# Wide experts of a mixture-of-experts kernel: 128 tokens in the narrow form plus 32 in fp32 on column quarters

## The chip, the cores and the metric

The kernel runs on one core of one Trainium2 chip. The metric is the device time of one launch in microseconds (us). The core has a matrix engine (TensorE, PE in the profile, with its weight loads shown apart as PEld), a vector engine (VectorE, DVE), an activation engine (ScalarE, ACT), GpSimd (POOL), SyncE (SP), and 16 DMA engines.

## The reference, cut to what matters

1024 tokens of width 1024 pass a mixer (pooling heads and attention heads, untouched by the change), then an expert layer and a final norm:

```
logits = h2 @ w_router + b_router ; top 4 of 32 experts per token, softmax gates
for each expert e, its tokens xb:
    a = xb @ w_up[e] + b_up[e]            # 1024 -> 2048
    hidden = min(a_glu, 7) * sigmoid(1.702 * min(a_glu, 7)) * (clip(a_lin, -7, 7) + 1)
    y = (hidden @ w_down[e] + b_down[e]) * gate     # 1024 -> 1024, added to the token's row
```

All of it is float32. Each expert has 12 MB of weights (w_up 8 MB, w_down 4 MB). The 4096 assignments give 128 tokens per expert in the mean: some experts have at most 128 tokens, others more.

## The kernel before, in words

**Items.** An item is one expert with up to 160 tokens. A table built on the chip puts every item into one of four classes by its token count, `WIDTHS = (128, 136, 152, 160)`, narrow ones first. For these inputs there are 32 items: 16 narrow, then 8 of 136, 7 of 152 and 1 of 160. Every engine runs the same loops over the items (`by_width`, L1212): narrow items, the last narrow one (whose successor is wide, `blocks` = 2), then one loop for each wider class.

**Narrow item** (`narrow`, L2142 on PE, L1860 on DVE). A float32 product is made of three products of fp32r numbers: x and each weight are split into a rounded part and a rest. 128 token rows are the stationary operand, the weights move, 512 columns at a time: for each of 8 row pieces of w_up, 4 banks times (x rounded, x rest on the rounded weights; x rounded on the weights' rest), that is 96 products (L2150) and 4 for the bias; for w_down 48 (L2231, L2238) and 2 (L2258). ACT writes the rounded weights piece by piece into five slots (`round_piece`, L1481, order `SLOT`), DVE overwrites the raw weights in place with the rest (`piece_rest`, L1829). The activation is in row form: sigmoid on ACT (L1518), three operations on DVE (L1843, L1848, L1851), then four PE transposes for each half (L2213). The next item's x is transposed in the middle of the item (`x_narrow`, L2136) and split by ACT (L1499, L1502) and DVE (L1823, L1826).

**Wide item** (`item`, L2276 on PE, L1912 on DVE). The up product is native float32: weights stationary (128x128), x moving with w = 136, 152 or 160 columns, 128 weight tiles, each two instructions in the profile (L2089). Nothing of w_up is rounded. Activations are in column form with a bias table `bup`. The down product takes 128 tokens in the split form (L2125, L2126, L2132, `split_down`), and the other tokens (up to 32) in native float32 as a stationary 128x32 operand on four quarters of the array's columns: quarter j takes 256 of the 1024 output columns and writes partitions 32j to 32j+31 of one bank (`rest_product`, L2093):

```
for j in range(4):
    c, n = 4 + j // 2, 256 * (j % 2)
    last = pe.matmul(psum[1][32 * j:32 * j + 32, 0:256], hid[:, k, P:], raw[c][:, k, n:n + 256],
                     start=(k == 0), stop=False)
```

**What sets the order.** The order on each engine is written out by hand; semaphores join the engines. SP loads the next item's six 2 MB chunks as soon as the current item has used each (`next_chunks`, L1267; s_pd counts the chunks used). POOL gathers the next item's token rows (L1341) and adds the result rows to memory (L1365). DVE finds the next item's row indices (L1754, L1758, L1764, L1766), PE helps with small products (`index_product`, L2055: 8 products, or 16 when `blocks` is 2). At the end the last item's rows are added on the chip, and 1024 rows are normed and stored (L1943 on DVE).

Of the kernel before, what the change touches and what calls it, by code (L numbers as in the profile page):

```python
# [25 lines left out]
F32 = mybir.dt.float32  # L26
F32R = mybir.dt.float32r
# [30 lines left out]
WIDTHS = (128, 136, 152, SLOTS)  # L58
# [29 lines left out]
def build(nc, x, g_mix, w_in, b_forget, w_pool, pool_scale, w_out, g_ffn, w_router, b_router,  # L88
          w_up, b_up, w_down, b_down, g_final, ident_in, out):
    ctx = ExitStack()  # L90
    with ctx:
# [44 lines left out]
        def item_chunk(e, c):  # L136

            w, c0 = (w_up, (0, D, CW, D + CW)[c]) if c < 4 else (w_down, (c - 4) * CW)
            return w[0, bass.ds(e, 1), :, c0:c0 + CW].rearrange("e (k p) n -> p (e k) n", p=P)

        def narrow_chunk(e, c):
# [946 lines left out]
        bup = m.take("b_up_t", [P, 2 * KT, NE], F32)  # L1088
# [19 lines left out]
        N_CLS, N_ROW = 6, 21  # L1108
# [4 lines left out]
        xs_at = m.at  # L1113
        xh = m.take("x_rounded", [P, U_PIECES, P], F32R)
        xl = m.take("x_rest", [P, U_PIECES, P], F32R)
        xg = m.take("xg", [P, KT, SLOTS], F32, at=xs_at)
        gl_at = m.at
        gl = m.take("glu", [P, 4, SLOTS], F32)
        sg_at = m.at
        sg = m.take("glu_sigmoid", [P, 4, SLOTS], F32)  # L1120
        ln_at = m.at
        ln_ = m.take("lin", [P, 4, SLOTS], F32)
        tm_at = m.at
        tm = m.take("glu_lin", [P, 4, SLOTS], F32)
        sgr = m.take("sigmoid_rows", [P, 512], F32, at=sg_at)
        lnr = m.take("lin_rows", [P, 512], F32, at=ln_at)
        hdr = [m.take(f"hidden_rows{p}", [P, 512], F32, at=a) for p, a in enumerate((tm_at, gl_at))]
        hid = m.take("hidden", [P, KT, SLOTS], F32)
# [3 lines left out]
        whi = [m.take(f"w_down_rounded{i}", [P, KT, CW], F32R) for i in range(2)]  # L1132
# [30 lines left out]
        BLK = (P, SLOTS - P)  # L1163
# [8 lines left out]
        s_xe = [sem("xg_even_done"), sem("xg_odd_done")]  # L1172
# [30 lines left out]
        GLU = (0, 2)  # L1203

        with nc.Block() as block:
            def class_ends(eng):
                return [eng.value_load(nit[0:1, c:c + 1], min_val=c + 2, max_val=MAX_ITEMS) for c in range(NCLS)]

            def last_item(eng):
                return eng.value_load(nit[0:1, NCLS:NCLS + 1], min_val=NCLS - 1, max_val=MAX_ITEMS)  # L1210

            def by_width(eng, ends, narrow, item):  # L1212

                last_narrow = eng.value_load(nit[0:1, NCLS + 1:], min_val=1, max_val=MAX_ITEMS)
                with eng.Fori(0, last_narrow) as i:
                    narrow(i, 1)
                with eng.Fori(last_narrow, ends[0]) as i:
                    narrow(i, 2)
                for w, first, last in zip(WIDTHS[1:], ends, ends[1:]):
                    with eng.Fori(first, last) as i:  # L1220
                        item(i, w, 2)

            def before_last(eng, i, w, n_items):

                return eng.If(i + 1 < n_items) if w == WIDTHS[-1] else nullcontext()

            def x_evac(eng, i, parity, blocks=2):

                for r in range(parity, 4, 2):
                    eng.wait_ge(s_xt, 4 * i + r + 1)  # L1230
                    for b in range(blocks):
                        dst = xg[:, 2 * r:2 * r + 2, b * P:b * P + BLK[b]]
                        src = psum[4 + r][:, 2 * b * P:2 * (b + 1) * P].rearrange("p (k t) -> p k t", k=2)[:, :, 0:BLK[b]]
                        if parity == 0:
                            last = eng.activation(dst, src, ACT.Copy)
                        else:
                            last = eng.tensor_copy(dst, src)  # L1237
                    last.then_inc(s_xe[parity], 1)

            @block.sync  # L1240
            def _(sp):
# [18 lines left out]
                for c in range(NCH):  # L1260
                    if c == 1:
                        n_items = sp.value_load(nit[0:1, NCLS - 1:NCLS], min_val=NE, max_val=MAX_ITEMS)
                        last_narrow = sp.value_load(nit[0:1, NCLS + 1:], min_val=1, max_val=MAX_ITEMS)
                        sp.wait_ge(s_rw[0], 16)
                    sp.dma_start(rows_of(raw[c], 2 if c < 4 else 4), narrow_chunk(e0, c)).then_inc(s_raw[c], 16)

                def next_chunks(i, narrow):  # L1267
                    e = sp.value_load(tab[0:1, bass.ds(i + 1, 1)], min_val=0, max_val=NE - 1)
                    for c in range(NCH):
                        sp.wait_ge(s_pd, i * NCH + (c + 1))  # L1270
                        if narrow:
                            sp.dma_start(rows_of(raw[c], 2 if c < 4 else 4), narrow_chunk(e, c)).then_inc(s_raw[c], 16)
                        else:
                            sp.dma_start(raw[c][:], item_chunk(e, c)).then_inc(s_raw[c], 16)

                with sp.Fori(0, last_narrow) as i:
                    next_chunks(i, True)
                with sp.Fori(last_narrow, n_items - 1) as i:
                    next_chunks(i, False)
# [13 lines left out]
            def _(pool):  # L1293
# [55 lines left out]
                pool.memset(hid[:, :, P:], 0.0).then_inc(s_zy, 1)  # L1349
                pool.memset(yr[1][:], 0.0).then_inc(s_zy, 1)  # L1350
                pool.memset(sel[:, :, SLOTS:], 0.0).then_inc(s_zy, 1)
                pool.wait_ge(s_zy, 3)
                pool.memset(rows[1][32:64, :], 0.0).then_inc(s_zy, 1)
                pool.wait_ge(s_zy, 4)
                pool.memset(rows[1][64:P, :], 0.0).then_inc(s_zy, 1)
# [959 lines left out]
```

## Time and profile before

| | |
|---|---|
| median of 3 runs | 1937.14 us (1936.47 to 1938.91) |
| the profiled execution's own time | 1937.01 us |
| its span (first to last instruction) | 1935.2 us |
| mean granted PE clock | 0.98 |
| PE busy | 96% of the span |
| DVE busy | 60% |
| ACT busy | 46% |
| DMA read and written | 266 GB/s over the span |

Times in rows are us from the start of the span. A row of the timeline has the start and length of a run of like instructions on one engine; the next start minus this start is what the run took, since a matmul's shown end overlaps its successor. "128*32" is a stationary operand of 128 rows and 32 columns, "128x256" the moving one. Matmuls of native fp32 appear as two instructions each.

### The profile page before, as it was taken

How to read it: one execution, taken by the hardware profiler on the slowest of the kernel's cores; microseconds unless marked ns; L12 is line 12 of the kernel's file. 1: busy time of each engine (PE TensorE's matmuls, PEld its weight loads, DVE VectorE, ACT ScalarE, POOL GpSimd, SP SyncE). 2: the span in 40 equal slices, each digit the busy share in tenths (PEclk: the TensorE clock that was granted, in tenths of full speed). 3: DMA queues.
4: the chain of work that ended last, by engine and by line, in shares of the span. 5: the costliest groups of instructions: out<-in, count | busy, mean ns of one | idle time of the engine just before them, and what ended most of it. 6: DMA issues, size and time to landing. Idle time of an engine off the chain costs nothing.

```text
span 1935.2 us, 33255 instructions
## 1 busy us (share of the span) xinstructions
PE 1854.1 (96%) x12118; PEld 1564.2 (81%) x12118; DVE 1159.7 (60%) x1693; ACT 884.0 (46%) x1212; POOL 254.2 (13%) x214
## 2 busy tenths in 40 slices
PE   7999988899599999999999999999999999999995
PEld 6777767688478888888888788888888889998884
DVE  5343356423799999999999844444444434344446
ACT  4312356422677777777777623333333222232234
POOL 0000000000211221221222111111111111111100
PEclk9999989999699999999999999999999999999998
DMA  5223863232699999999999978888888888777773
GB/s 197 72 82 135 249 146 78 64 120 98 256 407 387 365 375 358 372 370 356 376 367 354 370 255 283 283 283 283 283 283 284 285 285 281 255 277 260 263 255 146
DMA packets 176249, 507.86 MB, mean 262 GB/s; under 512 B 13704, under 2 KB 14344, under 8 KB 159746
## 3 DMA queue, kind: packets, MB, share of 16 engines
q1 hardware_dynamic: 159074, 457.65, 64.4%
q0 software_dynamic: 16000, 47.31, 8.6%
q10 hardware_dynamic: 1120, 2.16, 0.4%
q8 instruction: 35, 0.57, 0.1%
q14 instruction: 20, 0.16, 0.0%
HBM read 469.29 MB, written 46.33 MB: 266 GB/s over the span
## 4 chain that ended last, share of the span: by engine, by line
PE 75%; DVE 2%; DMA 2%; issue 1%; ACT 0%; SPq 0%; DVEq 0%; POOL 0%; ACTq 0%; POOLq 0%
PE ps L2089 26%; PE ps L2150 18%; PE ps L2231 6%; PE ps L2238 3%; PE ps L2125 3%; PE ps L2132 3%; PE ps L2099 3%; PE ps L2126 3%; PE ps L2071 2%; PE ps L1982 2%; PE ps L1984 1%; PE ps L1983 1%; DMA weights<-in_w_up 1%; PE ps L2213 1%; PE ps L2138 1%
## 5 line engine op out<-in xcount | busy, mean ns | idle before, releaser
L2089 PE MATMUL ps<-xg,weights 128*128 128x136 f32 (+2 forms) x4096 | 511.4, 287 | 2.6 <-DVE xg L1237 0.8
L2089 PEld LDWEIGHTS ps<-xg,weights 128*128 128x128 f32 x4096 | 505.1, 190 | 9.1 <-issue 9.1
L1835 DVE TENSOR_TENSOR weights_r<-weights,w_rounded 128x2048 fp32r<-128x2048 f32 x192 | 432.4, 2286 | 4.1 <-ACT w_rounded L1491 3.8
L1491 ACT ACTIVATE w_rounded<-weights 128x2048 fp32r<-128x2048 f32 x192 | 359.4, 1920 | 57.7 <-DVE weights_r L1835 30.0
L1365 POOL DMA_INDIRECT acc_d<-y_rows,row_index_now x62 | 111.8, 1803 | 804.5 <-ACT y_rows L1475 438.5
L1783 DVE TENSOR_TENSOR weights_r<-weights,w_down_rounded 128x1024 fp32r<-128x1024 f32 x128 | 148.1, 1219 | 28.4 <-PE ps L2103 28.4
L1341 POOL DMA_INDIRECT xg_rows<-h2g_d,row_index_next x64 | 108.0, 1688 | 339.1 <-DVE row_index_next L1766 205.5
L2150 PE MATMUL ps<-w_rounded,x_rounded 128*128 128x512 f32 x512 | 151.1, 397 | 0.0
L2150 PE MATMUL ps<-w_rounded,x_rest 128*128 128x512 f32 x512 | 148.7, 392 | 0.0
L1797 DVE TENSOR_SCALAR glu<-ps,b_up_t 128x136 f32<-128x136 f32 (+2 forms) x128 | 38.2, 361 | 178.0 <-PE ps L2089 178.0
L2150 PE MATMUL ps<-weights_r,x_rounded 128*128 128x512 f32 x512 | 129.9, 396 | 0.0
L1456 ACT ACTIVATE glu_sigmoid<-glu 128x544 f32<-128x544 f32 (+2 forms) x32 | 21.9, 685 | 229.4 <-DVE glu L1797 229.4
L1447 ACT ACTIVATE w_down_rounded<-weights 128x1024 fp32r<-128x1024 f32 x128 | 124.2, 1042 | 0.0
L2150 PEld LDWEIGHTS ps<-weights_r,x_rounded 128*128 128x128 f32 x512 | 96.2, 188 | 22.6
L2150 PEld LDWEIGHTS ps<-w_rounded,x_rest 128*128 128x128 f32 x512 | 96.7, 189 | 21.4
L2125 PE MATMUL ps<-w_down_rounded,hidden_r 128*128 128x512 f32 x256 | 113.4, 443 | 0.3 <-DVE hidden_rest L1789 0.3
L2150 PEld LDWEIGHTS ps<-w_rounded,x_rounded 128*128 128x128 f32 x512 | 95.5, 189 | 20.8
L1802 DVE TENSOR_SCALAR lin<-ps,b_up_t 128x136 f32<-128x136 f32 (+2 forms) x128 | 38.2, 361 | 112.1 <-PE ps L2089 111.2
L2126 PE MATMUL ps<-w_down_rounded,hidden_rest 128*128 128x512 f32 x256 | 100.6, 393 | 0.0
L1451 ACT ACTIVATE hidden_r<-hidden 128x512 fp32r<-128x512 f32 x32 | 20.2, 631 | 168.3 <-DVE hidden L1811 168.3
L680 PE MATMUL ps<-h_t_r,weights_r 128*128 128x512 f32 x192 | 77.8, 405 | 0.0
L681 PE MATMUL ps<-h_t_rest,weights_r 128*128 128x512 f32 x192 | 76.2, 397 | 0.0
(313 smaller groups left out, 2880.7 us busy)
## 6 DMA issues: line engine op xcount, KB each, us to landing
weights<-in_w_up SPq DMA_DIRECT2D x128, 2048.0 KB, 10.2
weights<-in_w_down SPq DMA_DIRECT2D x64, 2048.0 KB, 15.1
weights<-in_w_in SPq DMA_DIRECT2D x3, 2048.0 KB, 8.3
xt<-in_x SPq DMA_DIRECT2D x8, 512.0 KB, 4.1
qk_d<-stage_rounded SPq DMA_DIRECT2D x16, 256.0 KB, 2.5
qk_d<-stage_rest SPq DMA_DIRECT2D x16, 256.0 KB, 2.9
q_stack<-qk_d SPq DMA_DIRECT2D x16, 256.0 KB
k_stack<-qk_d SPq DMA_DIRECT2D x16, 256.0 KB
```

Source lines behind the costliest of these rows:

```text
L680: pe.matmul(o, w(k), hT_r[:, k, tok], start=(k == 0), stop=False)
L1341: pool.indirect_dma_start(out=rows[b][0:BLK[b], :], out_offset=None, in_=h2g_d, in_offset=bass.IndirectOffsetOnAxis(ap=ixn[0:BLK[b], b:b + ...
L1365: pool.indirect_dma_start(out=acc_d, out_offset=bass.IndirectOffsetOnAxis(ap=ixc[0:BLK[b], b:b + 1], axis=0), in_=yr[b][0:BLK[b], :], in_o ...
L1447: act.activation(quarter(whi[c - 4], q), quarter(raw[c], q), ACT.Copy).then_inc(s_wa, 1)
L1491: ins = act.activation(wh[SLOT[j]][:], src, ACT.Copy)
L1783: dve.tensor_tensor(quarter(raw_r[c], q), quarter(raw[c], q), quarter(whi[c - 4], q).bitcast(F32), ALU.subtract).then_inc(s_wb, 1)
L1835: ins = dve.tensor_tensor(piece_of(raw_r, j)[1], piece_of(raw, j)[1], wh[SLOT[j]][:].bitcast(F32), ALU.subtract)
L2089: last = pe.matmul(o, raw[c][:, k, t * P:(t + 1) * P], xg[:, k, 0:w], start=(k == 0), stop=(k == KT - 1))
L2125: pe.matmul(psum[2 * (c % 2)][:], uh[:, k, :], whi[c - 4][:, k, :], start=(k == 0), stop=False)
L2126: pe.matmul(psum[2 * (c % 2)][:], ul[:, k, :], whi[c - 4][:, k, :], start=False, stop=False)
L2150: return pe.matmul(psum[bank][:], x, w, start=start, stop=stop)
L2231: last = pe.matmul(psum[2 * half][:], u[:, k, :], w, start=(u is uh and k == 0), stop=False)
```

## The change

Wide items (all above 128 tokens) become one class. A wide item is a narrow item for its first 128 tokens, and a remainder of 32 slots runs beside it in native fp32 on the column quarters, for the up product too (quarter j takes columns 256j to 256j+255 of both halves, 512 in all, in bank 7). The remainder reads the raw fp32 weights, so DVE may write a piece's rest into them only after it (`rem_used`). The bias table `bup`, the column-form activations, `whi`, `xg` and the per-tile layout of the weight chunks go away; all items load their chunks by rows.

```diff
-WIDTHS = (128, 136, 152, SLOTS)
+WIDTHS = (128, SLOTS)
+REM = SLOTS - 128
+RC = D // 4
...
+                with eng.Fori(ends[0], last) as i:
+                    item(i, True, 2)
+                with eng.Fori(last, ends[1]) as i:
+                    item(i, True, 0)
...
+                    def up_rem(x, w, start=False, stop=False):
+                        for j, columns in enumerate(quarters(w)):
+                            last = pe.matmul(psum[7][REM * j:REM * j + REM, :].rearrange("p (a n) -> p a n", a=2), x, columns,
+                                             start=start, stop=stop)
+                        return last
+
+                    def up_rem_pair(c):
+
+                        if not wide:
+                            return
+                        pe.wait_ge(s_raw[c], 16 * i + 16)
+                        if c == 0:
+                            pe.wait_ge(s_xe[0], 3 * i + 3)
+                            pe.wait_ge(s_ye, 4 * i + 1)
+                            up_rem(selu[:, 0:REM].bitcast(F32), tb_r[:].bitcast(F32), start=True)
+                        for k in (2 * c, 2 * c + 1):
+                            last = up_rem(x_rem[:, k, :], piece_of(raw, k)[1], stop=(k == KT - 1))
+                        last.then_inc(s_up, 1)
```

The order on PE in a wide item (+ marks what a narrow item has not): bias and pieces 0, 1 of banks 1, 3 / + remainder of pieces 0, 1 with its bias / bias and pieces 0, 1 of banks 0, 2 / + remainder of pieces 2, 3 / rests 0, 1 / index product / rounded 2, 3 / + remainder of 4, 5 / rests 2, 3 / + remainder of 6, 7 / rounded 4, 5; rounded 6, 7 and rests 4 to 7 of banks 2, 0 / + two transposes of the remainder's hidden rows / rounded 6, 7 and rests of banks 3, 1 / + the remainder's down product and bias / transposes of hidden half 0 / transposes of the next x / down pair 0 / + eight transposes of the next remainder / down pair 1 and the rest as before.

```diff
+                def x_rem_transposes():
+                    for k in range(KT):
+                        last = pe.transpose(psum[6][:, RC + REM * k:RC + REM * (k + 1)], rows[1][0:REM, k * P:(k + 1) * P],
+                                            ident[0:REM, 0:REM])
+                    last.then_inc(s_xt, 1)
...
+                    if wide:
+                        pe.wait_ge(s_hf, 3 * i + 2)
+                        for t in range(2):
+                            last = pe.transpose(psum[7][:, t * P:(t + 1) * P], hd_rem[:, t * P:(t + 1) * P], ident[:])
+                        last.then_inc(s_up, 1)
...
+                    def down_rem(u, w, start=False, stop=False):
+                        for j in range(4):
+                            last = pe.matmul(psum[7][REM * j:REM * j + REM, RC:], u, w[:, RC * j:RC * j + RC], start=start, stop=stop)
+                        return last
```

On ACT a wide item has the narrow order with `sigmoid_rem` (256 columns) after `round_piece` 9, `hidden_rem_copy` after the first sigmoid, a copy of the next remainder's x, and `y_rem` (four copies of 256 columns). On DVE:

```diff
+                def rem_used(i, j):
+
+                    dve.wait_ge(s_up, 12 * i + (1 + j // 2 if j < U_PIECES else 9 + (j - U_PIECES) // 2))
...
+                    for j in range(0 if wide else AHEAD, 4):
+                        if wide:
+                            rem_used(i, j)
+                        piece_rest(i, j)
...
+                    if wide:
+                        hidden_rem(i)
+                        lin_rows(i, 0, wide)
+                        hidden_rows(i, 0, wide)
+                        lin_rows(i, 1, wide)
+                        hidden_rows(i, 1, wide)
+                        hidden_t_rest(i, 0, wide)
+                        rem_used(i, U_PIECES)
+                        piece_rest(i, U_PIECES)
+                        piece_rest(i, U_PIECES + 1)
+                        hidden_t_rest(i, 1, wide)
+                        rem_used(i, U_PIECES + 2)
+                        piece_rest(i, U_PIECES + 2)
+                        piece_rest(i, U_PIECES + 3)
```

`hidden_rem` is three operations on 128x256. The last narrow item now transposes the next x in its middle, as the others do, and no longer at its end. In the dispatch (the item table) the class dimension is 2 instead of 4, one addition goes, and the 16 transposes and two copies of the bias table go.

## Rows read from the trace of the kernel before

**Rows 1.** The page: busy time, and the chain that ended last

```profile
PE 1854.1 (96%) x12118; PEld 1564.2 (81%) x12118; DVE 1159.7 (60%) x1693; ACT 884.0 (46%) x1212; POOL 254.2 (13%) x214
...
PE 75%; DVE 2%; DMA 2%; issue 1%; ACT 0%; SPq 0%; DVEq 0%; POOL 0%; ACTq 0%; POOLq 0%
```

**Rows 2.** Two stretches (narrow, wide): length, PE, PEld, DVE, ACT, POOL busy, clock, DMA

```profile
560.00:1080.00 520.00, 519.52 (x2451) 421.26 (x2451) 494.87 (x422) 383.51 (x339) 121.56 (x58) 1.00 0.96 370
1128.00:1830.00 702.00, 700.37 (x5767) 624.78 (x5767) 311.77 (x648) 204.88 (x336) 77.06 (x56) 1.00 0.79 273
```

**Rows 3.** Timeline of PE: index products of neighbouring narrow and wide items

```profile
821.11 0.35 PE L2059 MATMUL ps<-token_id,select 128*128 128x2 bf16 x8
...
858.09 0.35 PE L2059 MATMUL ps<-token_id,select 128*128 128x2 bf16 x8
...
1321.97 0.54 PE L2059 MATMUL ps<-token_id,select 128*128 128x2 bf16 x16
1322.38 0.83 PE L2089 MATMUL ps<-xg,weights 128*128 128x136 f32 x5
```

**Rows 4.** Timeline of PE: first and last wide item begin; last narrow item's middle and end

```profile
1098.52 0.70 PE L2231 MATMUL ps<-w_rounded,hidden_r 128*128 128x512 f32 x2 [0.91 <-ACT hidden_r L1522]
...
1110.63 1.91 PE L2071 MATMUL ps<-ident,xg_rows 128*128 128x128 f32 x16
1113.37 15.09 PE L2089 MATMUL ps<-xg,weights 128*128 128x136 f32 x128 [0.83 <-DVE xg L1237]
1128.30 0.54 PE L2059 MATMUL ps<-token_id,select 128*128 128x2 bf16 x16
...
1863.83 35.04 PE L2089 MATMUL ps<-xg,weights 128*128 128x160 f32 x256
```

**Rows 5.** Timeline of PE: a narrow item's transposes and what surrounds them

```profile
838.02 0.60 PE L2213 MATMUL ps<-ident,hidden_rows 128*128 128x128 f32 x4
838.45 1.05 PE L2138 MATMUL ps<-ident,xg_rows 128*128 128x128 f32 x8
839.52 1.16 PE L2231 MATMUL ps<-w_rounded,hidden_r 128*128 128x512 f32 x4
```

**Rows 6.** Timeline of PE: the quarter products of a wide item and their neighbours

```profile
1533.79 0.81 PE L2089 MATMUL ps<-xg,weights 128*128 128x152 f32 x5
1534.53 1.93 PE L2099 MATMUL ps<-weights,hidden 128*32 128x256 f32 x32
1536.39 0.44 PE L2071 MATMUL ps<-ident,xg_rows 128*128 128x128 f32 x2
...
1542.04 1.93 PE L2099 MATMUL ps<-weights,hidden 128*32 128x256 f32 x32
1543.79 0.61 PE L2103 MATMUL ps<-bias_table,expert_select 128*32 128x256 f32 x8
1544.33 0.50 PE L2125 MATMUL ps<-w_down_rounded,hidden_r 128*128 128x512 f32 x1
1544.67 0.40 PE L2126 MATMUL ps<-w_down_rounded,hidden_rest 128*128 128x512 f32 x1
```

**Rows 7.** Groups by form: ACT and DVE steps that wide items will use

```profile
L1491 ACT ACTIVATE w_rounded<-weights 128x2048 fp32r<-128x2048 f32 x192 | 359.4, 1920 | 57.7 <-DVE weights_r L1835 30.0 <-PE ps L2150 14.3 <-DMA weights<-in_w_up 6.5
L1510 ACT ACTIVATE expert_select<-expert_rows_down 128x128 fp32r x16 | 4.6, 289 | 0.0
L1531 ACT ACTIVATE y_rows<-ps,gate_now 128x256 f32<-128x256 f32 x64 | 25.1, 476 | 38.1 <-PE ps L2258 38.1
L1843 DVE TENSOR_SCALAR lin_rows<-ps 128x512 f32<-128x512 f32 x32 | 22.0, 686 | 1.1
```

**Rows 8.** Timeline of DVE: rests of pieces, the handover, the final rows, the item table

```profile
854.63 4.50 DVE L1835 TENSOR_TENSOR weights_r<-weights,w_rounded 128x2048 fp32r<-128x2048 f32 x2
...
1911.67 0.15 DVE L1945 RECIPROCAL final_small<-final_small 128x1 f32<-128x1 f32 x1
...
495.02 0.41 DVE L1696 TENSOR_TENSOR items_after<-iota_item,to_item 32x256 f32<-32x256 f32 x1
```

More of the change, by code:

```diff
@@ L1270, in next_chunks @@
                         sp.wait_ge(s_pd, i * NCH + (c + 1))
[L1271 to L1279, printed above, removed]
+                        sp.dma_start(rows_of(raw[c], 2 if c < 4 else 4), item_chunk(e, c)).then_inc(s_raw[c], 16)
+                with sp.Fori(0, n_items - 1) as i:
+                    next_chunks(i)
                 last = last_item(sp)
@@ L1533, in y_narrow, with item @@
                             if q == 0:
-                                last.then_inc(s_ye, 2)
+                                last.then_inc(s_ye, 1 if wide and half == 0 else 2)
                         last.then_inc(s_eva, 1)
-                def narrow(i, blocks):
-                    if blocks == 2:
-                        act.wait_ge(s_zy, 5)
+                def item(i, wide, blocks):
+                    if blocks == 2 and not wide:
+                        act.wait_ge(s_zy, 2)
                     for j in range(AHEAD, U_PIECES + 1):
@@ new lines, in hidden_rows @@
+                def hidden_rows(i, part, wide):
+                    both = 2 if part == 0 and not wide else 1
+                    dve.wait_ge(s_evd, 3 * i + part + 2)
+                    dve.wait_ge(s_sg, 3 * i + part + 2)
+                    dve.scalar_tensor_tensor(out=hdr[part][:], in0=psum[part][:], scalar=LIMIT, in1=lnr[:],
+                                             op0=ALU.min, op1=ALU.mult).then_inc(s_tm, both)
+                    dve.wait_ge(s_tm, 3 * i + part + 2)
+                    dve.scalar_tensor_tensor(out=hdr[part][:], in0=sgr[:], scalar=s7[:], in1=hdr[part][:],
+                                             op0=ALU.min, op1=ALU.mult).then_inc(s_hf, both)
@@ L2139, in x_narrow, with quarters, item @@
                         if k % 4 == 3:
-                            last.then_inc(s_xt, 2)
-                def narrow(i, blocks):
-                    if blocks == 2:
-                        pe.wait_ge(s_zy, 5)
+                            last.then_inc(s_xt, 1 if k < 4 else 3 - blocks)
+                def x_rem_transposes():
[3 more added lines that the diff above has]
+                    last.then_inc(s_xt, 1)
+                def quarters(w):
+                    return [w.rearrange("p (a n) -> p a n", a=2)[:, :, RC * j:RC * j + RC] for j in range(4)]
+                def item(i, wide, blocks):
+                    if blocks == 2 and not wide:
+                        pe.wait_ge(s_zy, 2)
                     def n_of(bank):
@@ L2198, in narrow @@
                             last = up_rest(k, bank)
+                        last.then_inc(s_up, 5 if bank == 2 and not wide else 1)
+                    if wide:
+                        pe.wait_ge(s_hf, 3 * i + 2)
+                        for t in range(2):
+                            last = pe.transpose(psum[7][:, t * P:(t + 1) * P], hd_rem[:, t * P:(t + 1) * P], ident[:])
                         last.then_inc(s_up, 1)
@@ L2203, in narrow @@
                         last = up_rest(k, 3)
-                    last.then_inc(s_up, 1)
+                    last.then_inc(s_up, 1 if wide else 2)
                     for k in range(4, KT):
@@ L2258, in narrow @@
                         pe.matmul(psum[2 * half][:], selx[:], tb_r[:, half * 512:half * 512 + 512], start=False,
-                                  stop=True).then_inc(s_rd, 1)
-                    if blocks == 2:
-                        x_rows_ready(i + 1)
-                        for k in range(KT):
-                            x_transpose(k)
+                                  stop=True).then_inc(s_rd, 2 if half == 0 and not wide else 1)
                 pe.sem_inc(s_ip, 1)
```

484 lines of the change are left out of this document (156 added, 328 removed).

## The prediction

> **What bounds the kernel now.** I read the page first: PE is busy 96% of the span and is 75% of the chain that ended last [rows 1]. That average covers two kinds of item, so I took the stretches next [rows 2]. In both PE has no gap and the full clock (granted 1.00). In the narrow stretch DVE (494.87 of 520) and the DMA engines (share 0.96) are nearly full too; in the wide one DVE works 312 of 702 us and ACT 205, so PE alone sets the time. The change is thus priced in PE time per wide item, with a look at what the other engines, now used more, may hold up.
>
> **The period now.** The index product comes once per item at a fixed place. Narrow: 858.09 - 821.11 = 36.98 us [rows 3]. Wide: the first begins at 1113.37, the sixteenth at 1863.83 [rows 4], so 15 periods took 750.46, 50.03 each, a mean over 136, 152 and 160 columns. A wide item of the new form must stay near 50.0 to break even.
>
> **The new period, step by step.** The base is the narrow item, all of it PE work: 36.98. As a check, the transposes take 838.45 - 838.02 = 0.43 for a half of the hidden rows, twice, and 839.52 - 838.45 = 1.07 for x [rows 5], the index product 0.2; the remaining 34.85 over 150 products is 0.232 each, back to back. Added:
> 1. Second index block: 16 products take 1322.38 - 1321.97 = 0.41 [rows 3], 8 half of it: +0.20.
> 2. Remainder's down product with bias: 9 x 4 quarters x 2 instructions = 72 of 256 columns. The undisturbed run takes (1543.79 - 1542.04) / 32 = 0.0547 each [rows 6], so the four quarters do run side by side: +3.94.
> 3. Remainder's up product with bias: 72 instructions of 512 columns. None is in the trace. Bounds: 0.1067 each, if only the columns stream (four side by side at 2.4 GHz, two cycles per column and instruction, the pace that item 2's row shows less its 0.0014), and 0.109, twice item 2. I take 0.108: +7.77.
> 4. Entering and leaving the quarters. Five L2089 before it take 0.74 where their usual pace (14.93 / 128 = 0.117 for 136 columns, so 0.130 for 152) gives 0.65: +0.09. The first run of 32 takes 1.86 instead of 1.75: +0.11. The first normal product after it takes 1544.67 - 1544.33 = 0.34 instead of 0.23: +0.11 [rows 4, 6]. That is 0.31 per visit. There are five visits (four in the up part, one in the down part): +1.55.
> 5. Two transposes of the remainder's hidden rows: four take 0.43 [rows 5], so 0.2, and 0.1 for the slower start after them: +0.30.
> 6. Eight transposes of 32 rows for the next remainder. Not in the trace. Eight of 128 rows take 1.07 [rows 5]; these load as many columns but stream a quarter. Bounds 0.25 and 1.3 (a change of array form on top). The nearest row is 1.07, so +0.90.
> 7. A wait before step 5. From the end of rounded piece 4, PE has 24 products, 5.6 us, until it needs the hidden rows. Against it stands a chain: piece 8 takes slot 0, which piece 4 frees, so ACT starts then: 1.85 (mean 1.92, a little of which the next one overlaps), two selects 0.4, piece 9 1.85, sigmoid of 256 columns 0.4 (a copy of 256 is 0.48, less the overlap), then three DVE steps of 256 columns at 0.42 each (0.69 for 512) 1.3, handovers 0.5 [rows 7]: 6.3. PE waits 0.7 (bounds 0 and 1.5).
>
> Sum: 36.98 + 0.20 + 3.94 + 7.77 + 1.55 + 0.30 + 0.90 + 0.70 = 52.34.
>
> **What lies beside it.** ACT and DVE go from light to moderate: twelve roundings at 1.92 are 23 us, twelve rests at 2.25 [rows 8] 27 us, of 52. But they no longer run ahead freely. Rests 0, 1 start only after the first remainder visit; PE needs rest 0 some 4.5 us later (10 products 2.3, the second visit 2.0) and rest 1 after 0.9 more; they are ready after about 2.6 and 4.8: hidden, with 0.5 to spare. Rests 4 to 7 take 9.0 from the third visit; PE needs the last after 36 products (8.5) and one visit (2.0): 1 us to spare. At the end, DVE starts half 1 of the hidden rest when PE begins the last 34 products (7.9); the half itself 0.6, rests 10 and 11 4.4, five gate copies 0.7, first half of x 0.7, handovers 1.0: 7.4. Also covered, barely; if these slip, about 1 us per item appears. The raw chunks are loaded much earlier than needed: 12.6 MB of weights in 52 us is less than the 370 GB/s of the narrow stretch [rows 2]. SP's and POOL's queues keep their order, and a gather or a scatter has half an item of cover.
>
> **A rule weighed.** Step 6 goes by a row of 128-row transposes. The Trainium skill (TensorEngine Tiling (Array Packing), Instruction Overhead) gives each matmul a floor of about 60 cycles; by that alone eight transposes of 32 columns would cost 0.2 us, an estimate, and the sum would be 51.6 per item. No row here shows such a transpose.
>
> **Ends.** The last narrow item now transposes x in its middle, where PE already waited 0.91 for ACT [rows 4], so it costs nothing there; it adds the eight remainder transposes (0.9). The wide part can begin at 1110.63 + 0.9 = 1111.5 instead of 1113.37: -1.8. In the item table, three operations on 32x256 (0.41 each [rows 8]) halve their elements, about -0.14 each, a reduction loses 0.15 and an addition and a small step go: -0.8 on the chain to the first item. The bias table's transposes and copies lie beside the first gather: nothing. In the last item DVE begins the final rows at 1911.67 [rows 8], 47.8 after its start; in the new form it is free after rest 11, at about 49.4: +1.6. From there the end is the same.
>
> **The sum.** 15 x (52.34 - 50.03) = +34.6; -1.8 - 0.8 + 1.6 = -1.0; in all +33.6 us on the profiled execution's own 1937.0 (span 1935.2, 1.8 around it), which lies 0.1 under the median. Forecast: **1970.5 us**, slower by 1.7%.
>
> **The rivals.**
> - *As summed* (0.75). Between its own bounds (steps 6 and 7 at 0.25 and 0.3, or at 1.3 and 1.2 with 0.5 more for visits) the period is 51.3 to 53.7: 1955 to 1991.
> - *The visits are free* (0.08). The products of 512 columns are long enough to cover entering and leaving, the short transposes stream fast, and ACT keeps up. For it: the measured 0.31 is for short products. Against it: each visit must let its last four run out, and these are longer. Period 36.98 + 0.20 + 3.94 + 7.77 + 0.30 + 0.25 = 49.4; 15 x -0.6 - 1.6 = -11: 1926, faster. It decides where steps 4, 6 and 7 together cost under 0.9 per item instead of 3.15.
> - *Leaving costs more with 512 columns* (0.10). PE drains before it changes form: after 256 columns leaving cost 0.11 to 0.21 more [rows 6]; if a whole group of four must end before anything else enters, it is 0.43 for 512 columns, +0.22 to +0.4 in each of four visits, and two more changes for the 32-row transposes: +1.5 per item, period 53.8: 1993. The Trainium skill (TensorEngine Tiling (Array Packing), Key Properties) says: "Mode switching requires drain"; the 0.31 of rows 6 agrees that it is not free.
> - *In-place rests arrive late* (0.06). If the spare 0.5 to 1 us of the DVE chain is an illusion (slower reads of PSUM, a late slot on ACT), PE waits twice more per item, 1 to 2 us: 1985 to 2000.
> - *The quarters don't run side by side at 512 columns* (0.01). Step 3 would be 31 us and the time beyond 2300. The runs of 32 [rows 6] speak against it.
>
> **How the numbers follow.** Forecast and range come from the first case: 1970.5. The range 1955 to 1990 leaves out the free visits and most of the last two cases. A measurement can tell a change of about 0.2% (4 us) from none; within 4 us of 1937 the period would be 49.8 to 50.4, between the first two cases: 0.03. Faster: most of the second case, 0.06. Slower: 0.91.
>
> **What would show it.** In the profile after: index products of wide items 52.3 apart; runs of 16 and 24 quarter instructions of 512 columns at 0.108 (1.73 for 16); visits 0.3 longer than that; a wait of 0.7 on DVE's hidden rows before two transposes; eight short transposes in 0.9; narrow items at 36.97 still; the wide part starting near 1110.7. A period of 50 or less would make the forecast wrong, and so would PE waits that I have not named, on weights_r or x_rest.

## The result, and the profile after

Over four runs each, the changed kernel takes 1966.35 us (median; 1961.87 to 1968.88) and the kernel before 1938.03 (1936.47 to 1940.46): a ratio of 1.014, 95% interval [1.0127, 1.0152]. It is slower by 1.4%. The prediction was slower, 1970.5 us in a range of 1955 to 1990.

The profiled execution after has an own time of 1961.87 us and a span of 1959.5. From the page, busy time and the chain that ended last:

```profile
PE 1874.2 (96%) x10918; PEld 1397.8 (71%) x10918; DVE 1400.7 (71%) x1545; ACT 1130.9 (58%) x1324; POOL 245.2 (13%) x209
...
PE 71%; ACT 3%; DVE 2%; DMA 2%; issue 1%; ACTq 1%; POOL 0%; SPq 0%; DVEq 0%; POOLq 0%
```

Against [rows 1], PE's share is as it was. It has 1200 instructions fewer and 20 us more of work. DVE went from 60% to 71%, ACT from 46% to 58%. The two stretches (columns as in [rows 2]; the wide one has other ends, because the wide part begins and ends elsewhere):

```profile
560.00:1080.00 520.00, 518.73 (x2451) 420.75 (x2451) 493.88 (x422) 382.62 (x338) 119.40 (x56) 1.00 0.96 370
1120.00:1820.00 700.00, 693.14 (x4528) 463.02 (x4531) 500.92 (x497) 402.09 (x414) 67.09 (x54) 1.00 0.74 263
```

The narrow stretch has not moved. In the wide one DVE and ACT do much more than in [rows 2], and PE now stands for 7 of 700 us, where it stood for under 2. The clock is full in both. The view of waits names what PE stands for (us in total, times, the longest):

```profile
PE ps L2070 <- DVE hidden_rem L1765: 6.9, 14, 0.5
```

One whole wide item on PE, from one index product (L1959) to the next. L1992 is the up product of the 128 tokens and L2119 the rounded part of their down product. A visit is a stay in the column quarters: L1999 is one of the remainder's up product, L2091 the one of its down product. L2070 and L1976 are the transposes of the remainder's hidden rows and of its x. The columns are start, time to the end of the last, engine, line, operation, tiles, form, count, and the idle time before with its releaser:

```profile
1429.62 0.55 PE L1959 MATMUL ps<-token_id,select 128*128 128x2 bf16 x16
1430.04 1.17 PE L1992 MATMUL ps<-w_rounded,x_rounded 128*128 128x512 f32 x4
...
1433.86 1.92 PE L1999 MATMUL ps<-weights,x_rem 128*32 128x512 f32 x16
1435.71 2.13 PE L1992 MATMUL ps<-weights_r,x_rounded 128*128 128x512 f32 x8
1437.77 1.93 PE L1999 MATMUL ps<-weights,x_rem 128*32 128x512 f32 x16
...
1445.28 2.03 PE L1992 MATMUL ps<-weights_r,x_rounded 128*128 128x512 f32 x8
1447.80 0.44 PE L2070 MATMUL ps<-ident,hidden_rem 128*128 128x128 f32 x2 [0.49 <-DVE hidden_rem L1765]
1447.99 0.71 PE L1992 MATMUL ps<-w_rounded,x_rounded 128*128 128x512 f32 x2
...
1451.89 3.66 PE L2091 MATMUL ps<-weights,hidden_rem_t 128*32 128x256 f32 x64
1455.37 0.61 PE L2091 MATMUL ps<-bias_table,expert_select 128*32 128x256 f32 x8
1455.92 0.66 PE L2086 MATMUL ps<-ident,hidden_rows 128*128 128x128 f32 x4
...
1458.36 1.09 PE L2119 MATMUL ps<-w_rounded,hidden_rest 128*128 128x512 f32 x4
1459.38 0.68 PE L1976 MATMUL ps<-ident,xg_rows 32*128 32x32 f32 x8
1459.99 1.19 PE L2119 MATMUL ps<-w_rounded,hidden_r 128*128 128x512 f32 x4
1461.02 1.10 PE L2119 MATMUL ps<-w_rounded,hidden_rest 128*128 128x512 f32 x4
...
1472.68 1.06 PE L1999 MATMUL ps<-bias_table,expert_select_up 128*32 128x512 f32 x8
1473.57 1.90 PE L1999 MATMUL ps<-weights,x_rem 128*32 128x512 f32 x16
1475.40 0.72 PE L1992 MATMUL ps<-bias_table,expert_select_up 128*128 128x512 f32 x2
...
1477.91 1.92 PE L1999 MATMUL ps<-weights,x_rem 128*32 128x512 f32 x16
1479.76 2.13 PE L1992 MATMUL ps<-weights_r,x_rounded 128*128 128x512 f32 x8
1481.73 0.55 PE L1959 MATMUL ps<-token_id,select 128*128 128x2 bf16 x16
```

Read it by differences of starts, not by the printed times: matmuls overlap at their ends. The period is 1481.73 - 1429.62 = 52.11 us. A visit of 16 takes 1435.71 - 1433.86 = 1.85; the products on its two sides each lose about a tenth of a microsecond against their usual pace (the last eight before the index product take 1481.73 - 1479.76 = 1.97, and 1.87 where no visit stands beside them).

Where the wide part begins and where its last item begins:

```profile
1105.59 0.63 PE L1992 MATMUL ps<-bias_table,expert_select_up 128*128 128x512 f32 x2
...
1887.05 0.63 PE L1992 MATMUL ps<-bias_table,expert_select_up 128*128 128x512 f32 x2
```

Fifteen periods are 1887.05 - 1105.59 = 781.46, 52.10 each; with [rows 4] they were 750.46. So the periods bring +31.0 us. The last item and the end take 1959.5 - 1887.05 = 72.4, against 1935.2 - 1863.83 = 71.4: +1.1. The first wide item begins 7.8 us earlier (1105.59 for 1113.37): 1.5 of this lies between the first item's index product and the first wide item (609.2 us for 610.7), 6.3 ahead of that index product (496.41 for 502.72). The sum, +24.3, is the difference of the spans. The 6.3 are chance for the greater part, some 4.4 of them: in the eight profiled runs of variants of the changed kernel below, whose part before the experts is the same code as here, that index product comes at 498.5 to 503.4, at 500.8 in the mean, and here at 496.41. The profiled execution of after is also the fastest of its four runs. The medians differ by 28.3, which agrees with 24.3 and the 4.4.

### The profile page after: what moved, and what is told of

It is laid out like the page before. It is cut to its first block, busy times and chain, and to the rows that moved or that the text cites. A ratio compares the mean times of both kernels' runs of the same rounds, so it can differ in the third digit from the quotient of the medians.

```text
span 1959.5 us, 31467 instructions
## 1 busy us (share of the span) xinstructions
PE 1874.2 (96%) x10918; PEld 1397.8 (71%) x10918; DVE 1400.7 (71%) x1545; ACT 1130.9 (58%) x1324; POOL 245.2 (13%) x209
## 3 DMA queue, kind: packets, MB, share of 16 engines
q10 hardware_dynamic: 1120, 2.16, 0.3%
## 4 chain that ended last, share of the span: by engine, by line
PE 71%; ACT 3%; DVE 2%; DMA 2%; issue 1%; ACTq 1%; POOL 0%; SPq 0%; DVEq 0%; POOLq 0%
PE ps L1992 33%; PE ps L2119 12%; PE ps L1999 7%; PE ps L2126 6%; PE ps L2091 3%; PE ps L2086 2%; ACT w_rounded L1424 2%; PE ps L1970 1%; PE ps L1886 1%; PE ps L1888 1%; PE ps L1887 1%; DMA xg_rows<-h2g_d,row_index_next 1%; PE ps L2148 1%; ACT final_dump L1515 1%; PE ps L1976 0%
## 5 line engine op out<-in xcount | busy, mean ns | idle before, releaser
L1737 DVE TENSOR_TENSOR weights_r<-weights,w_rounded 128x2048 fp32r<-128x2048 f32 x384 | 860.4, 2284 | 118.6 <-PE ps L1999 114.4
L1424 ACT ACTIVATE w_rounded<-weights 128x2048 fp32r<-128x2048 f32 x384 | 720.5, 1919 | 254.3 <-PE ps L1992 162.8
L1992 PE MATMUL ps<-w_rounded,x_rounded 128*128 128x512 f32 x1024 | 304.8, 399 | 0.0
L1992 PE MATMUL ps<-w_rounded,x_rest 128*128 128x512 f32 x1024 | 297.4, 392 | 0.0
L1992 PE MATMUL ps<-weights_r,x_rounded 128*128 128x512 f32 x1024 | 263.1, 399 | 0.0
L1992 PEld LDWEIGHTS ps<-weights_r,x_rounded 128*128 128x128 f32 x1024 | 189.8, 188 | 69.5 <-issue 26.8
L1992 PEld LDWEIGHTS ps<-w_rounded,x_rounded 128*128 128x128 f32 x1024 | 188.0, 188 | 52.3 <-issue 13.4
L1992 PEld LDWEIGHTS ps<-w_rounded,x_rest 128*128 128x128 f32 x1024 | 192.8, 188 | 43.2
L2119 PE MATMUL ps<-w_rounded,hidden_r 128*128 128x512 f32 x512 | 143.2, 401 | 1.8 <-ACT hidden_r L1465 1.4
L2119 PE MATMUL ps<-w_rounded,hidden_rest 128*128 128x512 f32 x512 | 139.3, 394 | 0.0
L2126 PE MATMUL ps<-weights_r,hidden_r 128*128 128x512 f32 x512 | 137.6, 401 | 0.0
L1999 PE MATMUL ps<-weights,x_rem 128*32 128x512 f32 x1024 | 122.8, 597 | 0.0
L2119 PEld LDWEIGHTS ps<-w_rounded,hidden_rest 128*128 128x128 f32 x512 | 96.0, 188 | 22.7
L2119 PEld LDWEIGHTS ps<-w_rounded,hidden_r 128*128 128x128 f32 x512 | 92.4, 188 | 24.9 <-issue 4.5
```

Source lines behind the costliest of these rows:

```text
L1424: ins = act.activation(wh[SLOT[j]][:], src, ACT.Copy)
L1737: ins = dve.tensor_tensor(piece_of(raw_r, j)[1], piece_of(raw, j)[1], wh[SLOT[j]][:].bitcast(F32), ALU.subtract)
L1992: return pe.matmul(psum[bank][:], x, w, start=start, stop=stop)
L1999: last = pe.matmul(psum[7][REM * j:REM * j + REM, :].rearrange("p (a n) -> p a n", a=2), x, columns, start=start, stop=stop)
L2119: last = pe.matmul(psum[2 * half][:], u[:, k, :], w, start=(u is uh and k == 0), stop=False)
L2126: last = pe.matmul(psum[2 * half][:], uh[:, k, :], rest[:, k % 4, half * 512:half * 512 + 512], start=False, stop=False)
```

## The experiments

**Two single edits: the wait, and the number of visits.** The theory: a wide item costs 52.1 us because of what lies *around* the remainder's products, most of all the wait of the transposes L2070 and the entering and leaving of the quarters. The rival is that this is hidden or fixed, so that moving it gives nothing. The first run puts the two transposes behind the next rounded products:

```diff
-                    if wide:
-                        pe.wait_ge(s_hf, 3 * i + 2)
-                        ... (two transposes of hd_rem)
                     up_rounded(6, 3, 1).then_inc(s_fr, 1)
                     up_rounded(7, 3, 1).then_inc(s_fr, 1)
+                    if wide:
+                        pe.wait_ge(s_hf, 3 * i + 2)
+                        ... (the same)
```

> The two transposes of the remainder's hidden rows stand after rounded pieces 6 and 7 of banks 3 and 1 instead of before them. My theory (PE sets the period; in the kernel after it is 52.09 us per wide item, of which about 0.5 is PE waiting for DVE's hidden rows): the wait goes, the period falls by 0.45 to 0.60 to about 51.5, the whole by 8 us. Rival (the wait is only the first in a chain of ACT and DVE steps that sets the pace anyway): the wait shows up again before the remainder's down product or before the first hidden transposes, and the period stays within 0.15 of 52.09.

Measured: 1955.55 us (ratio to before 1.0089, [1.0072, 1.0106]), period 1481.42 - 1430.06 = 51.36. The timeline of PE in that kernel:

```profile
1449.42 0.38 PE L2072 MATMUL ps<-ident,hidden_rem 128*128 128x128 f32 x2
1449.56 2.11 PE L1992 MATMUL ps<-weights_r,x_rounded 128*128 128x512 f32 x8
1451.60 0.42 PE L2091 MATMUL ps<-weights,hidden_rem_t 128*32 128x256 f32 x4
```

No wait is left, and the gain of 0.75 a period is more than the 0.49 which the row of after prints as idle. The difference lies in the neighbours. In after, the eight rests ahead of the wait and the wait itself take 1447.80 - 1445.28 = 2.52, where eight rests without a stop take 1.87 (1087.43 - 1085.56 in the last narrow item); so the stop costs 0.65, of which the idle time shows only 0.49. The other 0.16 is the end of the last product, which no next one overlaps: the row of eight ends 2.03 after its start, where a next product would have begun after 1.87. (PE's ends are modelled; the 0.65 is from starts alone.) The transposes and the slower start behind them add 0.28. Here the same step costs 0.14, and the eight rests behind it take 2.04 where the eight ahead of the down visit took 1.96 in after, 0.08 more. Together 0.65 + 0.28 - 0.14 - 0.08 = 0.71, close to the 0.75 of the period. This wait is dearer than the idle time printed beside it.

The second run joins the four visits of the up part in two:

```diff
                         if banks == (0, 2):
                             up_rem_pair(0)
+                            up_rem_pair(1)
...
-                    up_rem_pair(1)
                     up_rest(0, 0, 1, 2, 3)
...
                     up_rem_pair(2)
+                    up_rem_pair(3)
                     up_rest(2, ...
...
-                    up_rem_pair(3)
```

> The four visits to the column quarters in the up part become two, with the same products: pieces 0 to 3 in one, 4 to 7 in one. Theory (each visit costs about 0.31 us for entering and leaving): period 52.09 - 0.6 = 51.5. Rival 1 (PE runs the products at the pace of the columns and the visits are free): 52.09. Rival 2 (the rests of pieces 0 and 1 now come too late or too early for nothing, and PE waits on them): above 52.09.

Measured: 1955.72 us (ratio 1.0084, [1.0068, 1.0101]), period 1482.55 - 1431.18 = 51.37: two visits fewer save 0.72 to 0.73, **0.36 a visit**. PE in that kernel:

```profile
1435.42 3.64 PE L1999 MATMUL ps<-weights,x_rem 128*32 128x512 f32 x32
1438.99 2.14 PE L1992 MATMUL ps<-weights_r,x_rounded 128*128 128x512 f32 x8
```

32 instructions take 3.57; two times 16 took 3.70 in after. The wait for the hidden remainder is untouched, at 0.49.

**Do the two gains add?** Both edits together.

> Two edits together: the hidden-remainder transposes moved behind the rounded products 6 and 7 of banks 3 and 1, and the remainder's four visits to the up product made two. If the wait and the visits are two separate costs, as the two single runs had it (0.75 and 0.72 us a wide item), the gains add: a period of 52.09 - 1.47 = 50.6 us and about 1944 us in all, ratio about 1.0035. If both only move one and the same wait (merging brings the remainder's last product forward, so that the hidden remainder is ready sooner), the gains overlap: a period near 51.3 us and about 1955 us.

Measured: 1944.29 us (ratio 1.0029, [1.0019, 1.0039]), period 1479.98 - 1429.32 = 50.66. They add, to 0.04 (52.10 - 0.75 - 0.73 = 50.62). The rival, one wait moved by both, falls.

**Half of each visit.** Each visit takes one piece of its two; pieces 1, 3, 5 and 7 of the remainder's up product are left out. The result of this kernel is wrong by what it leaves out; it measures what the products cost by themselves, and what then becomes late.

```diff
-                        for k in (2 * c, 2 * c + 1):
+                        for k in (2 * c,):
```

> Each visit in the up part takes one of its two pieces: the remainder's up product leaves out pieces 1, 3, 5 and 7, so 32 of 72 quarter instructions of 512 columns go, and the number of visits stays. Theory (0.108 us per instruction, four side by side): period 52.09 - 32 x 0.108 = 48.6, if the wait for the hidden rows does not change. Rival (a visit has a large fixed part of draining and the products are cheap): the period falls by less than 2.5. Rival (the rests on DVE set the pace): it falls by less than 2.5 as well, with new waits on weights_r.

Measured: 1916.61 us in one run, period 1463.42 - 1414.40 = 49.02, 3.1 less, and not 3.5. PE in that kernel:

```profile
1414.40 0.35 PE L1959 MATMUL ps<-token_id,select 128*128 128x2 bf16 x8
...
1418.65 1.06 PE L1999 MATMUL ps<-weights,x_rem 128*32 128x512 f32 x8
1419.64 2.14 PE L1992 MATMUL ps<-weights_r,x_rounded 128*128 128x512 f32 x8
...
1461.13 2.46 PE L1992 MATMUL ps<-weights_r,x_rounded 128*128 128x512 f32 x8
1463.42 0.55 PE L1959 MATMUL ps<-token_id,select 128*128 128x2 bf16 x16
```

A visit of 8 takes 0.99, one of 16 took 1.85: from the two, (1.85 - 0.99) / 8 = 0.1075 for an instruction and 0.13 for the visit, whatever its length. Four visits save 3.44. Of this 0.32 is given back in the last group before the index product: its eight rests take 1463.42 - 1461.13 = 2.29 and not 1481.73 - 1479.76 = 1.97. They wait for rest 1 on DVE. The view of PE prints no idle time there, but its weight loads (PEld) show the wait, before the four products of rest 1, and it comes in every wide item from 1120 to 1850 (14 times, 7.0 us in all); in after the weight loads never wait for a rest in the wide stretch:

```profile
1462.38 0.77 PEld L1992 LDWEIGHTS ps<-weights_r,x_rounded 128*128 128x128 f32 x4 [0.50 <-DVE weights_r L1737]
```

The same stretch on DVE, in this kernel and then in after:

```profile
1457.83 6.70 DVE L1737 TENSOR_TENSOR weights_r<-weights,w_rounded 128x2048 fp32r<-128x2048 f32 x3 [2.80 <-PE ps L1999]
```

```profile
1475.63 6.69 DVE L1737 TENSOR_TENSOR weights_r<-weights,w_rounded 128x2048 fp32r<-128x2048 f32 x3 [3.66 <-PE ps L1999]
```

Rest 1 is the second of these three, ready 4.5 us after the group begins: 1462.3 here, while PE wants it at 1461.13 + 0.93 = 1462.06 (0.93 for the four products of rest 0). In after it is ready at 1480.1 and wanted at 1480.7. So the slack of the rests that are made in place was 0.6 us, and they are the next thing to be late.

**Does the remainder's length matter?** The quarter products of the up part take 8 of their 32 token columns; tokens 8 to 31 of the remainder are left out of it. The rest of the kernel, its bias product and transposes among it, keeps 32.

```diff
-  up_rem(x_rem[:, k, :], ...)
+  up_rem(x_rem[:, k, 0:8], ...)      (and the quarter's output REM * j to REM * j + 8)
```

> The quarter products of the remainder's up part take 8 of the 32 token columns as stationary operand; the remainder's tokens 8 to 31 are left out of the up product. If the time of such a product depends only on its 512 moving columns, the period stays at 52.1 us and a visit of 16 at 1.85 us. If the stationary columns are charged too, the visits become shorter, by up to three quarters, and the period falls to as little as 47 us.

Measured: 1964.25 us in one run; 16 instructions of form 128*8 take 1439.41 - 1437.57 = 1.84, and the period is 52.01.

```profile
1437.57 1.90 PE L1999 MATMUL ps<-weights,x_rem 128*8 128x512 f32 x16
1439.41 2.13 PE L1992 MATMUL ps<-weights_r,x_rounded 128*128 128x512 f32 x8
```

So these products cost the same for 8 and for 32 stationary columns, where the old form, with x moving, paid by the column (48.4 us at 136, 51.9 at 152).

**The kernel before with the new classes.** The old form of a wide item, always with 160 columns.

```diff
-WIDTHS = (128, 136, 152, SLOTS)
+WIDTHS = (128, SLOTS)
```

> The kernel before with two classes instead of four: all 16 wide items go through the old form with 160 columns. Theory (the old form streams x: its period rose from 48.43 to 51.86 us from 136 to 152 columns, so 0.21 per column or a little more): 53.6 per item at 160, 16 items together about 55 us slower than before, about 1993 us; the new form at 52.09 is then the faster one by about 27 us, and the change loses only because eight items had 136 columns. Rival (the class merge costs nothing, the new form is slow whatever it is held against): within 10 us of 1938.

Measured: 1989.16 us (ratio 1.0267, [1.025, 1.0284]), and the period is 53.6:

```profile
1450.26 0.49 PE L2057 MATMUL ps<-token_id,select 128*128 128x2 bf16 x14
...
1503.86 0.49 PE L2057 MATMUL ps<-token_id,select 128*128 128x2 bf16 x14
```

So at 160 columns the new form is the faster one (52.1 for 53.6), and the rival, a new form that is slow whatever it is held against, falls. The change loses here because the wide experts of this data have few tokens above 128, and two of the three old classes were cheaper than 52.1: of the fifteen periods before, eight had 136 columns (48.4 us each) and seven 152 (51.9), 50.03 in the mean. Put as two parts: two classes instead of four cost (53.6 - 50.03) x 15 = 54 us, and the new form gives back (53.6 - 52.1) x 15 = 23. The times say the same: 1989.16 - 1966.35 = 22.8.

**Can the new form win?** On top of the two edits, the transposes of the next remainder's x stand right behind those of x, into bank 3, instead of between two groups of products.

```diff
+                        if blocks == 2:
+                            pe.wait_ge(s_evd, 3 * i + 3)
                         x_transposes(i + 1, blocks)
+                    if blocks == 2:
+                        x_rem_transposes()
...
                     down_rounded(0)
-                    if blocks == 2:
-                        x_rem_transposes()
```

> On top of the two edits of the run before it, the eight 32-row x-remainder transposes stand right behind the eight 128-row x transposes, into another bank, instead of between the rounded products of the down part. If what they cost at their old place is half the change of shape (0.10 us before them and 0.09 us behind) and half themselves (0.61 us), the period falls by 0.1 to 0.2 us, to about 50.4 us and 1942 us. If each 32-row transpose costs its own time wherever it stands and the change of shape is free, nothing moves (50.6 us).

Measured: 1945.70 us (ratio 1.004, [1.0024, 1.0055]), no faster than without this edit (1944.29), though the period fell as expected, from 50.66 to 50.52 (0.14; all 15 together 2 us). What took it back is a single place, the last narrow item. PE there, and under it the clock by stretches (columns as in [rows 2]):

```profile
1094.61 0.60 PE L2088 MATMUL ps<-ident,hidden_rows 128*128 128x128 f32 x4
1097.47 1.20 PE L1970 MATMUL ps<-ident,xg_rows 128*128 128x128 f32 x8 [2.26 <-DVE lin_rows L1745]
1098.60 1.06 PE L1976 MATMUL ps<-ident,xg_rows 32*128 32x32 f32 x8
1099.59 2.08 PE L2125 MATMUL ps<-w_rounded,hidden_r 128*128 128x512 f32 x4
1101.46 1.91 PE L2125 MATMUL ps<-w_rounded,hidden_rest 128*128 128x512 f32 x4
```

```profile
1096.00:1098.00 2.00, 0.53 (x5) 0.56 (x6) 1.97 (x4) 1.78 (x1) 0.00 (x0) 1.00 0.90 319
1098.00:1099.50 1.50, 1.50 (x13) 1.20 (x11) 1.47 (x3) 0.00 (x0) 0.00 (x0) 0.59 1.04 437
1099.50:1104.90 5.40, 5.40 (x15) 4.17 (x15) 1.54 (x1) 0.00 (x0) 0.00 (x0) 0.50 1.00 423
1104.90:1110.00 5.10, 5.10 (x25) 4.21 (x24) 2.82 (x3) 3.45 (x5) 0.00 (x0) 0.98 0.40 125
```

The new wait is for DVE to read the second linear half out of bank 3 (`lin_rows`), and in a narrow item DVE comes to it late, behind a piece's rest and the rest of hidden half 0: PE stood 2.26 us. Then the granted clock fell from 1.00 to 0.50 (1.2 GHz) for about 6 us, and four products took 1.71 to 1.87 instead of 0.92. Before it fell, PE had done only transposes around the stop: from the end of the up part at 1094.61 to the next product of 512 columns at 1099.59, 4.98 us. The whole passage, last narrow index product to first wide one, went from 43.1 us to 47.8.

**The bias by DMA.** On top of that, the remainder's up bias is brought in by four small DMAs and added by DVE; the eight quarter products of the bias go.

```diff
-                            up_rem(selu[:, 0:REM].bitcast(F32), tb_r[:].bitcast(F32), start=True)
...
+                def biased_rem(i):
+                    dve.wait_ge(s_up, 12 * i + 4)
+                    dve.wait_ge(s_br, 64 * i + 64)
+                    dve.tensor_tensor(gb_rem[:, 0:RC], psum[7][:, 0:RC], b_rem[:, 0, :], ALU.add)...
+                    dve.scalar_tensor_tensor(out=gb_rem[:, RC:], in0=psum[7][:, RC:], scalar=1.0, in1=b_rem[:, 1, :],
+                                             op0=ALU.add, op1=ALU.add)...
```

> On top of the three edits of e6, the remainder's up bias is brought in by four small DMAs and added on DVE instead of by 8 quarter products on PE (0.88 us measured for that visit). If PE remains the bound and DVE and the queue have the room that the profile shows (DVE busy 71%), the period falls by another 0.8 to 0.9 us, to about 49.6 us; with 15 wide periods that is about 1930 us, ratio about 0.996, faster than the kernel before. If the two extra DVE operations delay the in-place rests of pieces 6 and 7, which the half-visits run showed to be within about 0.5 us of being late, or the small DMAs delay the weights, the gain is lost in a wait of PE: a period of 50.4 us or more, about 1942 us, ratio 1.002.

Measured: 1933.38 us (ratio 0.9973, [0.9963, 0.9983]), period 1474.08 - 1424.38 = 49.70, with no wait on PE in the wide part. Its weight loads now wait for the rest of piece 7 on DVE, behind the two new operations, 0.2 us in each wide item (3.0 in 15; none in the run before): the delay that the second case of the expectation names has begun, and costs 0.05 an item (the eight products around it take 1441.59 - 1439.68 = 1.91 for 1.86). The passage into the wide part still takes 46.9: the stop is there again (2.14 us), and behind it the granted clock is 0.50 from 1102 to 1106.

**The entry mended.** In the last narrow item alone, the x-remainder transposes stand behind the rounded products of the second down piece, so they come some 4 us later, and their wait for bank 3 some 2 us later, ahead of that piece.

```diff
-                        if blocks == 2:
+                        if blocks == 2 and wide:
                             pe.wait_ge(s_evd, 5 * i + 5)
                         x_transposes(i + 1, blocks)
-                    if blocks == 2:
+                    if blocks == 2 and wide:
                         x_rem_transposes()
...
                     down_rounded(0)
+                    if blocks == 2 and not wide:
+                        pe.wait_ge(s_evd, 5 * i + 5)
                     down_rounded(1)
+                    if blocks == 2 and not wide:
+                        x_rem_transposes()
```

> As the run with the bias by DMA, except that the last narrow item keeps the x-remainder transposes of the first wide item out of the place where they wait for the up part to be evacuated: there they stand behind the rounded products of the second down piece. In the adjacent runs PE stood 2.3 us at that place in that item and the next 12 products took 0.43 us each instead of 0.23. If that stop is what made the first wide item late, the passage from the last narrow index product to the first wide one falls from 46.9 to about 42.3 us, the wide period stays at 49.68, and the time is 1933.4 - 4.6 = about 1929 us, ratio about 0.995. If the slow products come from something else at the entry to the wide items, the passage stays above 45 us and the time about 1932 us.

Measured: 1928.99 us (ratio 0.9948, [0.993, 0.9965]), the fastest of all here: 0.5% under the kernel before. The passage is 1123.70 - 1081.28 = 42.42, the period 49.70. PE at the same place as above, the two ends of the passage around it, and then the wide stretch:

```profile
1081.28 0.38 PE L1983 MATMUL ps<-token_id,select 128*128 128x2 bf16 x9
...
1098.39 0.60 PE L2111 MATMUL ps<-ident,hidden_rows 128*128 128x128 f32 x4
1099.78 1.06 PE L1994 MATMUL ps<-ident,xg_rows 128*128 128x128 f32 x8 [0.79 <-DMA xg_rows<-h2g_d,row_index_next]
1100.60 1.17 PE L2148 MATMUL ps<-w_rounded,hidden_r 128*128 128x512 f32 x4
...
1123.70 0.45 PE L1983 MATMUL ps<-token_id,select 128*128 128x2 bf16 x12
```

```profile
1120.00:1820.00 700.00, 700.00 (x4626) 489.46 (x4625) 534.21 (x549) 421.24 (x436) 71.41 (x56) 1.00 0.82 282
```

In the same item the stop is now 0.79 us, for the DMA that brings the token rows, and the clock stays at 1.00 from 1098 to 1112. This edit moved two things at once: the stop became shorter, and the eight short transposes left the place behind it, so that only 1100.60 - 1098.39 = 2.21 us lie between two products of 512 columns, for 4.98 before. Which of the two kept the clock up is not shown. PE is busy for all of 700 us of the wide stretch.

## Why the prediction was right

- **Base and index block.** The narrow items stayed at 36.97 us, and the second index block costs 1430.04 - 1429.62 = 0.42 for both. As predicted.
- **Steps 2, 3 and 4, the quarter products and their visits, 13.26 together.** Measured in the item shown: down part 4.03, up part 1.85 + 1.85 + 0.89 + 1.83 + 1.85 = 8.27, and 0.1 to 0.2 around each of the five visits, 0.8 to 1.0: 13.1 to 13.3. The split holds too: 0.1075 for an instruction of 512 columns (taken: 0.108), and a visit costs 0.36 by the run with two fewer, 0.13 + 0.10 + 0.10 by the rows (taken: 0.31). The price measured on 256 columns before carried over to 512. The rivals on both sides of it fall: visits are not free, and leaving is not dearer behind long products. The Trainium skill (TensorEngine Tiling (Array Packing), Key Properties) says that changing the form needs a drain, and the runs agree that it costs; the size had to be measured.
- **Step 5.** Predicted 0.30; the two transposes take 0.19 and the products behind them 0.09 more than usual: 0.28.
- **Step 6.** Predicted 0.90; the eight take 0.61, with 0.10 lost in front and 0.10 behind: 0.80. A transpose of 32 rows costs 76 ns beside its neighbours, so the floor of about 60 cycles of the Trainium skill (TensorEngine Tiling (Array Packing), Instruction Overhead), by which all eight would have taken 0.2 us, an estimate, is not what this form pays; the nearest row of the trace was the better guide.
- **Step 7, the wait.** Predicted 0.70; 0.49 is printed as idle, and 0.65 is what the stop costs. The chain was read rightly, from slot 0 to the third DVE step: from the end of rounded piece 4 (1441.57) to the transposes (1447.80) it takes 6.2 us, where 6.3 was predicted.
- **The sum per item.** Predicted 52.34, measured 52.10. Fifteen times the difference is 3.6 us of the 5.3 by which the forecast of +33.6 exceeds the difference of the medians, 28.3.
- **The ends.** The handover to the wide part was put at -1.8. From the index product of the last narrow item to the first wide item it takes 1105.59 - 1074.01 = 31.58, and 1113.37 - 1079.91 = 33.46 before: -1.9. (Over all narrow items it is 1.5; 0.4 was lost again in the earlier ones.) Last item: +1.6 predicted, +1.1 measured, and the path was the one named: rest 11 ends, and the final rows begin on DVE at 1935.59, 48.5 after the item's start (47.8 before; 49.4 predicted). So 0.7 of the 1.1 lies there, and 0.4 behind it, where the prediction had put nothing. The -0.8 in the item table can't be told from the few microseconds by which the part ahead of it varies between runs.
- **In-place rests.** Put at 0.5 us to spare for rest 1, and it is 0.6. The other covers, for rests 4 to 7 and for the end of the item, held as well: in the wide stretch neither PE nor its weight loads wait for a rest. The rival that they arrive late was false for this kernel and true as soon as the visits got shorter.

One reading in the prediction is off without harm: the 50.03 is called a mean over 136, 152 and 160 columns, but the fifteen periods are eight of 136 and seven of 152; the one item of 160 is the last and lies outside them.

What the prediction did not say is why the form loses. The kernel before with the new classes shows it: against equal columns the new form wins 1.5 us an item. It loses because one wide class replaces two that were cheaper, at 136 and 152 columns.

## What to carry to other kernels

A change of the array's form has a fixed price here, some 0.36 us a visit, so gather the small products into as few visits as their buffers allow, and then look at which buffer comes free later for it. Padding a class cost by its width where the padded tokens were moving columns, and nothing, from 8 to 32, where they were stationary. The break-even is against the mean of what was replaced, not against its widest. When a new wait is put on the busiest engine, price it in every kind of item that runs the code, the one at the seam between two loops too.

## What the hardware showed that was not expected

- A stop costs more than its idle time: 0.65 us for a printed 0.49, since the last product ahead of it is overlapped by none.
- One stop of 2.26 us between transposes in otherwise dense work (granted clock 1.00 before and during it) was followed by about 6 us at 0.50, and the passage grew by 4.7 us (43.1 to 47.8), where the idle time in it grew by 1.7 (2.26 for 0.54). With the stop of 2.14 us of the next kernel gone, and the short transposes moved, the time fell by 4.4 us (1933.38 to 1928.99, and 46.88 to 42.42 in the passage). A stop of 0.79 in its place did not move the clock, nor did the stops of 0.49 in every wide item of after.
- Four column quarters in native fp32 run side by side at 0.1075 us for 512 columns and 0.0544 for 256 (3.48 / 64), and take the same time with 8 stationary columns as with 32.
